# Mixing layers in another order: the scan's heads beside the q, k, v and gate projections, attention beside the scan's output projection

### What does this kernel compute?

```python
for l in range(DEPTH):                                  # DEPTH = 2
    h = rms_norm(x, norm1_g[l]) * (1.0 + sc1) + sh1     # sh1, sc1, ... from c_act @ w_ada[l] + b_ada[l]
    proj = h @ w_in[l]
    q, k, v, iq, ik, iw, z, xbc, dt_raw, ga, gm = jnp.split(proj, SPLIT_POINTS, axis=-1)
    q = apply_rope(rms_norm(q), cos, sin)               # 16 heads of 64; k the same
    o_attn = dsa_attention(q, k, v, iq, ik, iw, n_keep) @ w_attn_o[l]   # 64 keys kept by the index scores
    xbc = jax.nn.silu(causal_dwconv(xbc, ...))
    xs, bm, cm = jnp.split(xbc, ...)
    y = ssd_scan(xs * dt_g, a_dt, bm, cm)               # 32 heads, 4 groups
    y = (y + xs * d_skip) * jax.nn.silu(z)
    y = rms_norm(y of each group, ssm_norm_g)
    o_ssm = y @ w_ssm_o[l]
    mixed = (sigmoid(ga) * o_attn + sigmoid(gm) * o_ssm) @ w_out[l]
    x = x + g1 * mixed
    h = rms_norm(x, norm2_g[l]) * (1.0 + sc2) + sh2
    val, gate = jnp.split(causal_dwconv(h @ w_up[l], ...), 2, axis=-1)
    x = x + g2 * ((jax.nn.silu(gate) * val) @ w_down[l])
return second_block(x, ...)                             # one more layer: three kinds of attention, then an MLP
```

### What does the change do?

The order of the stream is now a list (ORDER). A mixing layer runs: index projections with `dt` in the same unit (one unit of 104 columns where there were two), the scan's inputs with the index scores and the group products between the units, z, then the scan's 32 heads with q, k, v and both gate projections beside them, then attention with the whole scan output projection beside it, then the attention output and the output projection. The rotation reads q, k and the index from the gemm bank; k is multiplied by its root of the mean square after the rotation, and that of q is folded into the scale of the scores. The decay is applied in the bank, the exponents come from a high and a low row in the rounded type over 64 partitions, attention works on pairs of heads, and where a new input arrives in halves the first two units take their first halves first (`crossed_units`).

```diff
-U_IDX, U_Q, U_KV, U_XBC, U_Z = 0, 4, 8, 16, 28
-U_GA, U_AO, U_GM, U_SO, U_OUT, U_UP, U_DN = 36, 40, 44, 48, 56, 60, 82
+U_IDX, U_XBC, U_Z, U_Q, U_K, U_V = 0, 3, 15, 23, 27, 31
+U_GA, U_GM, U_SO, U_AO, U_OUT, U_UP, U_DN = 35, 39, 43, 47, 51, 55, 77
+def crossed(u):
+    return [(u, 0), (u + 1, 0), (u, 1), (u + 1, 1)]
+ORDER = (crossed(U_IDX) + parts(U_IDX + 2, U_SO) + parts(U_SO, U_AO, SO_CHUNKS) + crossed(U_AO) + parts(U_AO + 2, U_OUT)
+         + crossed(U_OUT) + parts(U_OUT + 2, U_UP) + crossed(U_UP) + parts(U_UP + 2, U_DN) + parts(U_DN, U_DN + 4, DN_CHUNKS))
...
 # VectorE: the rotation
-            def rope(x, heads, tab, tt):
...
+            def rope_products(src, heads, tab, w):
+                n = TT * heads * 32
+                views = [w[:, i, 0:n].rearrange("p (t h e) -> p t h e", t=TT, e=32) for i in range(4)]
+                t = [tab[i].unsqueeze(2).to_broadcast([P, TT, heads, 32]) for i in range(4)]
+                x = [src[:, :, :, 0:32], src[:, :, :, 32:64]]
+                dve.drain()
+                for i, half in enumerate((0, 1, 1, 0)):
+                    ins = V.tensor_tensor(views[i], x[half], t[i], ALU.mult)
+                return ins, views
+            def rope_sums(dst, views):
+                dve.drain()
+                V.tensor_tensor(dst[:, :, :, 0:32], views[0], views[1], ALU.subtract)
+                return V.tensor_tensor(dst[:, :, :, 32:64], views[2], views[3], ALU.add)
...
+                def token_unit(u):
+                    i, j = (u - U_Q) // 4, (u - U_Q) % 4
+                    bank_u, read = unit_done(l, u)
+                    src = by_head(bank_u[:].rearrange("p (t n) -> p t n", t=TT))
+                    dve.wait_ge(qk_squared, l * 8 + u - U_Q + 1)
+                    ins, views = rope_products(src, 4, [rt[:, q] for q in range(4)], rope_work)
+                    ins.then_inc(read, 1)
...
+                    V.tensor_reduce(out=sums, in_=by_head(q_squares), axis=AX.X, op=ALU.add).then_inc(qk_reduced, 1)
+                    rope_sums(by_head(qkv[:, i, :, 256 * j:256 * j + 256]), views)
...
 # VectorE: the scan
-                        V.tensor_tensor(decayed[:, h % 4, :], probs[:, b, :], CB[:, h // 8, :], ALU.mult).then_inc(g_ready, 1)
+                def decay(h):
+                    b, k = S.use(l, S_SSM + h)
+                    n = l * 32 + h
+                    dve.wait_ge(decay_done, n + 1)
+                    if n >= 4:
+                        dve.wait_ge(y_done, n - n % 2 - 2)
+                    V.tensor_tensor(decayed(h), S.bank[b][:, 0:CW], CB[:, h // 8, :], ALU.mult).then_inc(S.read[b], 1)
+                    dve.drain().then_inc(g_ready, 1)
...
+                for h in range(16):
+                    decay(h)
+                    if h % 2:
+                        if h > 1:
+                            y_gate(h // 2 - 1)
+                        token_unit(U_Q + h // 2)
+                    if h % 4 == 2:
+                        ada(ada_tile(l, "scan", 8 + h // 4))
...
+                attention(l, lambda h: keep_bias, between)
...
 # TensorE
+            def crossed_units(l, u, chunk, xh, xl, signal, first, second):
+                for p, ready in ((0, first), (1, second)):
+                    pe.wait_ge(signal, ready)
+                    part(l, u, p, chunk, xh, xl)
+                    part(l, u + 1, p, chunk, xh, xl)
...
-                    pick = ident[:, h:h + 1].to_broadcast([P, P])
-                    ins = products([(o[:, 0:SEQ], pick, cs_row[:, :]), (o[:, SEQ:CW], pick, cs_row[:, P:SEQ]),
+                    row = pick[:, h:h + 1].to_broadcast([64, P])
+                    ins = products([(o[:, 0:SEQ], row, cs_split[:, :]), (o[:, SEQ:CW], row, cs_split[:, P:SEQ]),
...
+                for i in range(12):
+                    unit(l, U_XBC + i, feature_chunk, HH, HL)
+                    if i == 0:
+                        pe.wait_ge(idx_rot, l + 1)
+                        turn_tokens(l, T_IQ, lambda r: iq[:, :, 256 * r:256 * r + 256], 2)
...
+                decay_exponents(0)
+                for h in range(16):
+                    decay_exponents(h + 1)
+                    part(l, *scan_part(h), token_chunk, HH, HL)
+                    if h % 2:
+                        pair_y(h - 1)
...
+                for p in range(HEADS // 2):
+                    if l < DEPTH and p < 7:
+                        so_part(2 * p)
+                    if p < 7:
+                        scores(p + 1)
+                    if l < DEPTH and p < 7:
+                        so_part(2 * p + 1)
+                    if p:
+                        values(2 * p - 2)
+                        values(2 * p - 1)
+                    for h in (2 * p, 2 * p + 1):
+                        pe.wait_ge(exp_done, l * HEADS + h + 1)
+                        turn(l, t0 + h, [(c, P, probs[:, h % 2, c:c + P], P) for c in (0, P, 2 * P)])
```

More of the change, by code:

```diff
@@ L326, in _ @@
                     load_chunk(g)
[L328 to L337, removed]
+                for at, tile in slots:
+                    if g == at:
+                        load_ada(tile)
                 if l < DEPTH and c == NCH - 1:
-                    for b in range(2):
-                        sp.wait_ge(gemm_read[b], gemm_use(l, U_DN - 2 + b)[1] + 1)
+                    for o in range(U_DN - 2, U_DN):
+                        b, k = gemm_use(l, o)
+                        sp.wait_ge(gemm_read[b], k + 1)
                     sp.wait_ge(up_first, (l + 1) * FT)
@@ L384, in high, with ahead, unit_done, square @@
                 A(w_hi[:, s, 0:n], w_raw[:, s, 0:n], ACT.Copy).then_inc(hi_ready, 1)
[L386 to L398, removed]
-                act.wait_ge(chunk_done, unit_end(l, u))
[L401 to L407, removed]
+            def ahead(l, chunks):
+                for u, p in chunks:
+                    high(chunk_at(l, u, p) + RING)
+            def unit_done(l, u):
+                act.wait_ge(chunk_done, unit_end(l, u))
+                return gemm_of(l, u), gemm_read[gemm_use(l, u)[0]]
+            def square(j, summed=None):
+                if summed:
+                    b, k = gemm_use(summed[0], summed[1] + j)
+                    act.wait_ge(gemm_read[b], k + 1)
+                A(sq[:, 2 * j:2 * j + 2, :], XT[:, 2 * j:2 * j + 2, :], ACT.Square).then_inc(sq_ready, 1)
             def sum_root(l, which):
@@ L446, in z_chunk, with residual_units @@
[L446 to L452, removed]
+            def residual_units(l, u0):
+                chunks = crossed(u0) + parts(u0 + 2, u0 + 4)
+                ahead(l, chunks[0:5])
+                square(0, (l, u0))
+                square(1, (l, u0))
+                ahead(l, chunks[5:7])
+                square(2, (l, u0))
+                square(3, (l, u0))
+                ahead(l, chunks[7:8])
@@ new lines, in down_units @@
+            def down_units(l, u0, chunks, squared):
+                for j in range(4):
+                    for p in range(chunks):
+                        if squared and j == 3 and p == chunks - 1:
+                            square(2, (l, u0))
+                            square(3, (l, u0))
+                        if chunk_at(l, u0 + j, p) + RING < N_CHUNKS:
+                            ahead(l, [(u0 + j, p)])
+                    if squared and 0 < j < 3:
+                        square(j - 1, (l, u0))
@@ new lines, in y_high, with decayed_exp @@
+            def y_high(l, hf):
+                hi = YBH if hf else HH
+                if not hf:
+                    act.wait_ge(chunk_done, unit_end(l, U_SO - 1))
+                for f in range(8):
+                    act.wait_ge(y_scaled, l * 16 + 8 * hf + f + 1)
+                    A(hi[:, f, :], zg[:, 8 * hf + f, :], ACT.Copy).then_inc(y_hi, 1)
+            def decayed_exp(l, h):
+                b, k = S.use(l, S_SSM + h)
+                act.wait_ge(S.full[b], k + 1)
+                A(S.bank[b][:, 0:2 * P], S.bank[b][:, 0:2 * P], ACT.Exp, bias=neg_cs[:, 0, h:h + 1])
+                A(S.bank[b][:, 2 * P:CW], S.bank[b][:, 2 * P:CW], ACT.Exp, bias=neg_cs[:, 1, h:h + 1]).then_inc(decay_done, 1)
@@ L454, in turn_evac, with turn_round @@
+            def turn_round(l, i, dst, r):
+                b, k = T.use(l, i)
+                act.wait_ge(T.full[b], k + 1)
+                A(dst[:, 2 * r:2 * r + 2, :], T.bank[b][:], ACT.Copy).then_inc(T.read[b], 1)
             def turn_evac(l, h, t0):
@@ L484, in _ @@
             act.wait_ge(x_full, 16)
-            squares(None)
+            for j in range(4):
+                square(j)
             act.wait_ge(sin_arg, 1)
@@ new lines, in _ @@
+                act.wait_ge(qk_sum, l + 1)
+                A(root[:, 0:2, :].rearrange("p a b -> p (a b)"), small[:, 64:128], ACT.Sqrt).then_inc(qk_root, 1)
+                y_roots(0)
+                for h in range(16, 32):
+                    decayed_exp(l, h)
+                    late_parts([scan_part(h)])
+                    if 18 <= h < 22:
```

(128 more changed lines are left out.)

982 lines of the change are left out of this document (466 added, 516 removed).

### Where does the old version spend its time?

One profiled execution on the slowest core, in us unless ns is written; L12 is line 12 of the kernel. 1 busy time (PEld: TensorE's weight loads), 2 busy tenths in 40 slices (PEclk: granted clock), 3 DMA queues, 4 the chain that ended last, 5 costly groups with the idle time before them and its releaser, 6 DMA issues.

```text
span 2056.2 us, 34067 instructions
## 1 busy us (share of the span) xinstructions
PE 1787.1 (87%) x13514; PEld 1707.4 (83%) x13514; DVE 1160.6 (56%) x1840; ACT 875.5 (43%) x1427; POOL 1175.3 (57%) x480
## 2 busy tenths in 40 slices
PE   8987689999688999679498999867999796967999
PEld 8977689888587999679497988756999796767999
DVE  3289647677624786459946667643685228343410
ACT  2233354544334663224264544333565443324542
POOL 1246665455255889437484445435788675025886
PEclk8689799999889999869799999988999998569999
DMA  6233345454233558334355543514466653013564
GB/s 247 82 103 126 131 165 212 148 174 153 105 108 119 186 189 290 117 94 144 103 167 183 193 140 123 199 55 133 149 190 184 224 157 121 1 42 123 186 189 139
DMA packets 85950, 302.76 MB, mean 147 GB/s; under 512 B 9889, under 2 KB 12961, under 8 KB 85537
## 3 DMA queue, kind: packets, MB, share of 16 engines
q1 hardware_dynamic: 85792, 300.59, 44.4%
HBM read 299.50 MB, written 1.05 MB: 146 GB/s over the span
## 4 chain that ended last, share of the span: by engine, by line
PE 66%; DVE 18%; DVEq 5%; issue 5%; ACT 3%; POOL 2%; DMA 1%; SPq 0%; ACTq 0%; POOLq 0%
PE gemm_bank L1293 51%; PE turn_bank L1401 2%; DVEq L1065 2%; POOL w_lo L366 2%; DVE work L771 1%; PE score_bank L1293 1%; PE turn_bank L1368 1%; PE score_bank L1419 1%; DVE work L755 1%; PE outp_bank L1386 1%; PE score_bank L1368 1%; DVEq L754 1%; PE score_bank L1418 1%; DMA ada_w<-in_w_ada 1%; DVE work L757 1%
## 5 line engine op out<-in xcount | busy, mean ns | idle before, releaser
L366 POOL TENSOR_TENSOR w_lo<-w_raw,w_hi 128x1024 fp32r<-128x1024 f32 (+1 forms) x476 | 1175.1, 2477 | 869.3 <-ACT w_hi L384 869.0
L384 ACT ACTIVATE w_hi<-w_raw 128x1024 fp32r<-128x1024 f32 (+1 forms) x476 | 492.8, 1038 | 694.9 <-PE gemm_bank L1293 666.7
L1293 PE MATMUL gemm_bank<-h_hi,w_hi 128*128 128x256 f32 x1984 | 573.9, 289 | 94.5 <-DVE h_lo L682 31.8
L1293 PE MATMUL gemm_bank<-h_lo,w_hi 128*128 128x256 f32 x1984 | 566.0, 285 | 0.0
L1293 PE MATMUL gemm_bank<-h_hi,w_lo 128*128 128x256 f32 x1984 | 565.8, 285 | 0.0
L1293 PEld LDWEIGHTS gemm_bank<-h_hi,w_hi 128*128 128x128 f32 x1984 | 384.6, 194 | 107.3 <-DVE h_lo L682 33.0
L1293 PEld LDWEIGHTS gemm_bank<-h_lo,w_hi 128*128 128x128 f32 x1984 | 384.7, 194 | 0.1
L1293 PEld LDWEIGHTS gemm_bank<-h_hi,w_lo 128*128 128x128 f32 x1984 | 384.0, 194 | 0.0
L1293 PE MATMUL gemm_bank<-w_hi,h_hi 128*128 128x256 f32 (+3 forms) x736 | 216.1, 294 | 21.5 <-DVE h_lo L682 9.6
L682 DVE SCALAR_TENSOR_TENSOR conv<-gemm_bank,params_sb,conv 128x255 f32<-128x255 f32 (+1 forms) x320 | 139.6, 478 | 139.5 <-ACT conv L536 67.7
L1293 PE MATMUL gemm_bank<-w_lo,h_hi 128*128 128x256 f32 (+3 forms) x736 | 216.4, 294 | 0.0
(11 more groups left out here) (256 smaller groups left out, 2778.4 us busy)
## 6 DMA issues: line engine op xcount, KB each, us to landing
w_raw<-in_stream SPq DMA_DIRECT2D x458, 512.0 KB, 3.5
ada_w<-in_w_ada SPq DMA_DIRECT2D x80, 512.0 KB, 4.6
ada_first<-in_w_ada SPq DMA_DIRECT2D x16, 512.0 KB, 11.4
w_raw<-in_stream SPq DMA_DIRECT2D x8, 256.0 KB, 2.6
alibi_sb<-in_alibi SPq DMA_DIRECT2D x1, 1920.0 KB, 8.4
rows_sb<-in_rows SPq DMA_DIRECT2D x1, 1536.0 KB, 11.6
residual<-in_x_t SPq DMA_DIRECT2D x1, 1024.0 KB, 7.4
out_x<-residual SPq DMA_DIRECT2D x4, 256.0 KB, 4.6
```

What stands on the lines that cost most here:

```text
L366: nc.gpsimd.tensor_tensor(w_lo[:, s, 0:n], w_raw[:, s, 0:n], w_hi[:, s, 0:n].bitcast(f32), ALU.subtract).then_inc(lo_ready, 1)
L384: A(w_hi[:, s, 0:n], w_raw[:, s, 0:n], ACT.Copy).then_inc(hi_ready, 1)
L1293: ins = M(o, a, b, start=first and i == 0, stop=last and i == len(passes) - 1, skip_group_check=True)
```

### What were the times without the change?

| | |
|---|---|
| median of 3 runs | 2062.99 us (2058.2 to 2066.12) |
| the profiled execution | 2058.27 us, its span 2056.2 us |
| TensorE (PE) busy | 1787.1 us, 87% of the span |
| VectorE (DVE) busy | 1160.6 us, 56% |
| GpSimd (POOL) busy | 1175.3 us, 57% |
| ScalarE (ACT) busy | 875.5 us, 43% |
| mean granted TensorE clock | 0.901 of full |
| chain of waits, by engine | PE 66%, DVE 18%, DVE queue 5%, issue 5%, ACT 3%, POOL 2% |

### Did it help?

The edit saved 5.5% of the run time.

| | before | after |
|---|---|---|
| median of 4 runs each | 2060.59 us (2057.43 to 2066.12) | 1947.86 us (1946.93 to 1950.46) |
| after / before | | 0.9446, 95% interval 0.9425 to 0.9467 |
| span of the profiled execution | 2056.2 us | 1948.8 us |
| TensorE busy, mean granted clock | 1787.1 us, 0.901 | 1725.1 us, 0.924 |
| VectorE busy | 1160.6 us | 1005.3 us |

The changed kernel is 112.7 us faster; the two profiled executions differ by 107.4 us. The two mixing layers give nearly all of it. They are 513.0 and 513.5 us long, against 562.4 and 568.2 us before, which is 49.4 and 54.7 us less; the second block gives 7.4 us (426.2 to 418.8 us).

What follows compares the result with a forecast made beforehand. The prediction took TensorE to bound the kernel, held up by VectorE in the mixing layers; 40, 15, perhaps 8 and about 4 us made 67 us a layer, 134 for both, plus some 6, so 1923 us, range 1865 to 1985.

Steps and rivals of the forecast that it cites:

- The sum: Whole kernel: 67 us a layer, 134 us for both mixing layers, and some 6 us from crossed halves, giving 1923 us.
- halves that cross: Where a new input arrives in halves, the crossed halves were to add some 6 us.
- TensorE bounds the kernel: Mixing layers: TensorE held up by VectorE chains, then below its clock; second layer 568.20 us, 487.25 busy, clock 0.89.
- Half of the 81 us of idle time: Each mixing layer: half of TensorE's idle time counted as gained, 40 us a layer.
- 15 us a layer of slow clock: Each mixing layer: 15 us of TensorE's slow clock gained along with the idle time.
- the forecast's rate of 20 us for 171 matmuls: Undisturbed stretch at full clock, 0.117 us a matmul; the second layer's 3647 would need about 427 us, an estimate.
- The change spreads VectorE's work over the projections: Mixing layers: VectorE's q and k norm and rotation and scan-end normalisation spread over projections; chunks run across both ends.
- The narrower type of the exponents: Exponents' matmuls in the mixing layers: perhaps 8 of the 21.3 us of their larger form given back.
- The merged narrow unit: Index projections with dt in one unit, in each mixing layer: about 4 us gained.
- The way to the other side: Rotation holds one of two gemm banks; 1.5 us more for each of 118 chunks, near 2090 us; slower given 0.06.

### Why was the prediction right in its time, and where its steps failed?

The main cause, with a little over half of the measured 112.7 us, is that q and k are rotated straight from the gemm bank, in an order where that chain stands between the scan's heads. With this rotation alone put back to an SBUF copy the kernel took 2007.67 us, so 60 us of the gain hang on it. Some 47 of them come from the operands: with the copy kept but the bank read, it took 1966.16 us. One of the rotation's instructions with two SBUF operands that meets a GpSimd subtraction lasts until just past its end: with the rotation from the copy, the 10 sums that started during a subtraction took 2.54 or 2.55 us, the 6 between two took 0.42 or 0.43 us. In the kernel before, 20 of the rotation's 48 instructions started so and took 2.71 to 2.89 us instead of 0.69 us. The other 2.6% of the time came with the rotation still from SBUF, from the order and the rest of the change together.

- *The sum: 134 us from the two layers and 6 from halves that cross; 1923 us, range 1865 to 1985.* Measured 1947.86 us, in the range, but in part by luck. The layers gave 49.4 and 54.7 us and the second block 7.4 us, yet two terms came short, two were exceeded, and the shorter VectorE instructions, the main cause, were no term of the sum. The halves that cross can be read in TensorE's waits for newly normalised inputs, which fell from 60.1 to 52.5 us in all; no run took them back.
- *TensorE bounds the kernel, held up by VectorE in the mixing layers and then slow.* It held: in the second layer 20 us of idle time and 34.7 us of busy time went, and the granted clock of the layer rose from 0.89 to 0.93. With the rotation from SBUF, the stretch of the first 16 heads fell from clock 1.00 to 0.87 and took 114 instead of 82 us with the same matmuls: what VectorE holds up is paid a second time in the clock.
- *Half of the 81 us of idle time, 40 us a layer, is gained.* This step failed in size: 20 us. The forecast let chunks run across the end of the scan, but the three chunks placed there run out, and the wait for the normalised output fell only from 15.5 to 13.7 us. The index work holds TensorE as long as before, 9.8 us in the second layer against 5.9 and 3.5 us: VectorE copies the turned index projections only after some 8 us of small operations. And new waits of 8.2 us for a score bank came.
- *15 us a layer of slow clock come back.* Undersized. At the forecast's rate of 20 us for 171 matmuls at full clock, the slow part of the second layer's busy time was 60.7 us before (487.25 us, 3647 matmuls) and is 39.1 us after (452.55 us, 3535 matmuls), some 22 us less, an estimate that has the slow narrow chunks below in it.
- *The change spreads VectorE's work over the projections.* This held in part, and as the whole cause it failed. Behind the lump of norm and rotation TensorE had waited 31.8 us for the convolution and, through ScalarE and GpSimd, 22.0 us more for the low parts of chunks, a wait that the prediction didn't name. In the changed kernel these are 15.1 and 0.2 us, and with the rotation put back to SBUF still 15.0 and 0.3 us, so not the bank but the rest of the change, its order in it, took them away. But there TensorE waited 57.5 us for a score bank behind the slow rotation, against 16.2 us in the changed kernel. And the kernel before, with the norm and rotation of k spread between the convolution units, gained only 0.57%: the wait moved to the turning of q and k. What the prediction didn't see is that the work shrinks: VectorE went from 357.89 to 281.97 us in the layer. Rotation and decays, with the same arithmetic, went from 37.6 to 18.0 us and from 39.2 to 17.8 us; most of the rest is work that VectorE no longer does, as q's and k's squares (10.2 us, now on ScalarE) and the scaling of the row maxima (16.8 us, now folded into another instruction). The spread of one instruction's duration in the trace of before, 0.68 to 2.9 us, was the sign, and the prediction took these durations as given.
- *The narrower type of the exponents gives 8 us a layer.* Failed: with full float32 put back the kernel took 1949.33 us, no difference. TensorE was then busy 5.2 us more in the second layer, and its waits for the score bank fell from 16.2 us in the changed kernel to 9.6 us in all.
- *The merged narrow unit gives about 4 us a layer.* Undersized, by the traces alone. In the chain of waits the eight index chunks of before, four of them narrow, took 29.90 us:

```profile
64.58 29.90 PE gemm_bank L1293 x192
```

  After, six index chunks and two full chunks of the scan's inputs took 24.20 us:

```profile
67.73 24.20 PE gemm_bank L1426 x192
```

  At 2.9 us for a full chunk the six took about 18.4 us, 11.5 us less. Nearly all of that is the two chunks of 32 columns, which are gone. In the second layer of before they ran from 878.2 to 888.4 us, with TensorE busy throughout at a granted clock of 0.50, that is 1.2 GHz (window, length, busy and count of TensorE, its weight loads, VectorE, ScalarE and GpSimd; clock; DMA share, GB/s):

```profile
878.20:888.40 10.20, 10.20 (x50) 10.20 (x50) 0.37 (x2) 2.11 (x2) 5.79 (x3) 0.50 0.36 108
```

  No run put the narrow unit back, so this is read, not shown by itself.
- *The way to the other side: the rotation holds one of two banks behind VectorE's other work, 1.5 us for each of 118 chunks.* It didn't come: among TensorE's waits in the changed kernel none is for a gemm bank that the rotation's products still hold. Its price was also reckoned wrongly: 118 chunks are one layer's, and 177 us on top of 1923 us make 2100 us, not 2090; for both layers it would be 354 us. What did come is that other work stands behind the rotation in VectorE's order: with the same rotation in the old order, TensorE waited 10.1 us a layer for the turned index projections instead of 3.8 us, and the kernel still gained 1.62%.

What stays open is the 2.6% that the changed kernel keeps without the rotation from the bank (0.9738). The traces name its likely parts, the waits for the convolution and the low parts and the narrow unit, but the order, the narrow unit, the crossed halves, the scan's norm under the gates and attention beside the scan's output projection were not taken apart by runs. The decay in the bank gave nothing that can be seen: putting it back too, beside the rotation from SBUF, changed 2007.67 into 1997.94 us. There ScalarE frees the score bank ahead of VectorE, and the waits for that bank, 57.5 us, became 56.4 us of waits for decayed tiles. Beside the rotation from the bank it was not put back.

### What carries over to other kernels?

Where one instruction of VectorE on one shape has durations that differ threefold, look at what GpSimd does at that moment before trying to hide the work: an operand read from the bank instead of an SBUF copy can be worth more than a new place in the order. A chain that TensorE waits for between two chunks pays twice, once as idle time and once in the clock (here 20.8 us more of idle time made a stretch 32 us longer), so shortening it is worth more than its microseconds. Cycles of TensorE saved beside such a chain, as in the exponents, may give nothing while the chain sets the pace. And durations of matmuls that overlap must not be added up to a saving; the busy time of the stretch is the measure.

### What did the runs show of the hardware?

VectorE's product of two 128x512 SBUF tiles took 0.68 us at best and 2.9 us while GpSimd subtracted without a pause; the profile books all of it as VectorE's busy time. The product of a bank tile and an SBUF tile never varied by more than 15 ns in 64 instances. The sum of two SBUF tiles took 424 to 426 ns throughout in the changed kernel, where all 16 fell between GpSimd's subtractions; with the rotation from SBUF it took 2.54 or 2.55 us where it started during one (10 of 16) and 0.42 or 0.43 us in a gap. Two chunks of 32-column matmuls kept TensorE busy without a break for 10.2 us at a granted clock of 0.50; the two of 72 columns just ahead had run at 0.99. The Trainium skill, "VectorE: DVE Perf Modes", section "Rules for kernel authors", offers for elementwise work on a matmul's output a copy to SBUF first if many operations follow; with GpSimd as busy as here (60% of the changed kernel's span), rotating from such a copy cost 2.9% of the time of before, 0.7% of it by the copy itself.
